# The second half of sixteen expert tiles' partitions holds the lower halves of the operands

## The edit

Tile 0 stays a full tile, tiles 1 to 16 are tiles of at most 64 rows, and the rest are full ones. In a half tile the upper halves of the 64 rows stand in columns 0 to 63 of the stationary operand (XH, AH) and their lower halves in columns 64 to 127, so that each step has two products, with WH and with WL. The lower half of the result is in partitions 64 to 127 of PSUM. For gate/up ScalarE copies it into the unused lower partitions of the bias operand BR, and the bias matmul, whose selector has a shifted identity there, adds it to the upper half. For down it is copied to LOWER and added by two matmuls with the shifted identity FOLD, in the next iteration, after which the result is kept and scattered. The product of the lower rows with WL, which the kernel before leaves out, comes with it.

The routing counts, for each expert, whether its last tile has at most 64 rows (experts 1 to 31), gives the first 16 such tiles the places 1 to 16, and sets the others behind them; this takes two running sums. The expert of each tile is now read from a matmul of the slot tables. Each loop over tiles is split into written-out bodies at the seams between kinds and two loops.

```diff
+HALF = P // 2
+
+
+HALVES = E // 2
+MAX_TILES = 1 + HALVES + T * TOPK // (HALF + 1)
...
+        def is_half(tile):
+
+            return 1 <= tile <= HALVES
...
+            def gu_chunk_half(at_chunk, k):
+
+                pe.wait_ge(lo_done, at_chunk + 1)
+                b = k % BUFS
+                for g in range(4):
+                    for n, ws in enumerate((WH, WL)):
+                        mm = pe.matmul(PS[:, 2 + g, :], XH[:, k, :], ws[:, b, g * 512:(g + 1) * 512],
+                                       start=(k == 0 and n == 0), stop=False, skip_group_check=True)
+                mm.then_inc(pe_chunk, 1)
+
+            def dn_chunk_half(at_chunk, q):
+
+                pe.wait_ge(lo_done, at_chunk + 1)
+                b = q % BUFS
+                for r in range(2):
+                    for g in range(2):
+                        o = r * D + g * 512
+                        for n, ws in enumerate((WH, WL)):
+                            mm = pe.matmul(PS[:, 6 + g, :], AH[:, 2 * q + r, :], ws[:, b, o:o + 512],
+                                           start=(q == 0 and r == 0 and n == 0), stop=False, skip_group_check=True)
+                mm.then_inc(pe_chunk, 1)
+
+            def fold_y(tile):
+                pe.wait_ge(fold_ready, 1)
+                pe.wait_ge(y_lower, tile)
+                for g in range(2):
+                    mm = pe.matmul(PS[:, 6 + g, :], FOLD[:], LOWER[:, g * 512:(g + 1) * 512], start=False, stop=True,
+                                   skip_group_check=True)
+                mm.then_inc(y_folded, 1)
...
+            def body(i, m):
+                before_half, half, next_half = (is_half(m + d) for d in (-1, 0, 1))
                 pe.wait_ge(gate_ready, i + 1)
                 pe.wait_ge(up_ready, i + 1)
                 pe.wait_ge(xl_ready, i + 2)
                 for k in range(GU):
-                    gu_chunk(i * CHUNKS + (GU + k), k)
+                    (gu_chunk_half if next_half else gu_chunk)(i * CHUNKS + (GU + k), k)
+                    if k == 1 and before_half:
+                        fold_y(i - 1)
                     if k == 3:
                         turn_act(i + 1)
-                pe.wait_ge(sel_ready, i + 2)
-                gu_bias()
+                if not next_half:
+                    pe.wait_ge(sel_ready, i + 2)
+                    if half:
+                        pe.wait_ge(lower_cleared, 1)
+                    gu_bias()
                 pe.wait_ge(al_ready, i + 1)
                 turn_rows(i + 3)
                 pe.wait_ge(y_kept, i + 1)
                 for q in range(DN):
-                    dn_chunk(i * CHUNKS + (2 * GU + q), q)
+                    (dn_chunk_half if half else dn_chunk)(i * CHUNKS + (2 * GU + q), q)
+                    if q == 0 and next_half:
+                        pe.wait_ge(sel_ready, i + 2)
+                        pe.wait_ge(gu_lower, i + 1)
+                        gu_bias()
+
+            for i in range(2):
+                body(i, i)
+            with pe.Fori(2, HALVES - 2) as i:
+                body(i, 2)
+            for i in range(HALVES - 2, HALVES + 2):
+                body(i, i)
+            with pe.Fori(HALVES + 2, last_tile) as i:
...
+            def keep_gu_lower(i):
+                act.wait_ge(pe_chunk, i * CHUNKS + (GU + GU))
+                act.activation(BR[HALF:P], PSF[HALF:P, 2 * 512:6 * 512], ACT.Copy).then_inc(gu_lower, 1)
+
+            def keep_y_lower(i):
+                act.wait_ge(pe_chunk, i * CHUNKS + (GU + CHUNKS))
+                act.activation(LOWER[HALF:P], PSF[HALF:P, 6 * 512:8 * 512], ACT.Copy).then_inc(y_lower, 1)
+
+            def keep_y_half(i):
+                act.wait_ge(y_folded, i)
+                act.wait_ge(y_free, i + 1)
+                act.wait_ge(weight_ready, i + 1)
+                act.activation(Y[0:HALF], PSF[0:HALF, 6 * 512:8 * 512], ACT.Copy, scale=WC[0:HALF, 0:1]).then_inc(y_kept, 1)
...
+            def body(i, m):
+                before_half, half, next_half, last_half = (is_half(m + d) for d in (-1, 0, 1, 2))
+                for k in range(4, 7):
                     hi(i, k)
-                keep_turned(i + 1)
-                for k in range(8, 12):
+                if before_half:
+                    keep_y_half(i - 1)
+                hi(i, 7)
+                keep_turned(i + 1, HALF if half else P)
+                for k in range(8, 11):
                     hi(i, k)
-                keep_gathered(i + 3)
-                sig(i + 2)
-                for k in range(12, 15):
-                    hi(i, k)
-                keep_y(i)
+                if next_half:
+                    keep_gu_lower(i)
+                hi(i, 11)
+                keep_gathered(i + 3, XH, HALF if last_half else P)
+                if not next_half:
+                    sig(i + 2)
+                hi(i, 12)
+                hi(i, 13)
+                if next_half:
+                    sig(i + 2, HALF)
+                hi(i, 14)
+                if half:
+                    keep_y_lower(i)
+                else:
+                    keep_y(i)
...
+            v.memset(NS, 0.0)
+            v.tensor_scalar(NB, CNT, float(HALF), None, ALU.is_gt)
             step(v.tensor_scalar(TL, CNT, 0.0, None, ALU.is_gt))
             for full in range(1, NT):
+                v.scalar_tensor_tensor(out=NB, in0=CNT, scalar=float(full * P + HALF), in1=NB, op0=ALU.is_gt, op1=ALU.add)
                 step(v.scalar_tensor_tensor(out=TL, in0=CNT, scalar=float(full * P), in1=TL, op0=ALU.is_gt, op1=ALU.add))
 
-            step(v.tensor_scalar(TL[:, 0:1], TL[:, 0:1], 1.0, None, ALU.max))
-            step(v.tensor_copy(TEND[0], TL))
-            k, n = 0, 1
-            while n < E:
-                v.tensor_copy(TEND[1 - k][:, 0:n], TEND[k][:, 0:n])
-                step(v.tensor_tensor(TEND[1 - k][:, n:E], TEND[k][:, n:E], TEND[k][:, 0:E - n], ALU.add))
-                k, n = 1 - k, 2 * n
-            tend = TEND[k]
-            step(v.tensor_tensor(TSTART, tend, TL, ALU.subtract))
+            def running(pair):
+                k, n = 0, 1
+                while n < E:
+                    v.tensor_copy(pair[1 - k][:, 0:n], pair[k][:, 0:n])
+                    step(v.tensor_tensor(pair[1 - k][:, n:E], pair[k][:, n:E], pair[k][:, 0:E - n], ALU.add))
+                    k, n = 1 - k, 2 * n
+                return pair[k]
+
+            step(v.tensor_tensor(NS[:, 1:E], TL[:, 1:E], NB[:, 1:E], ALU.subtract))
+            step(v.tensor_copy(SUMH[0], NS))
+            send = running(SUMH)
+            step(v.tensor_tensor(SE, send, NS, ALU.subtract))
+            step(v.scalar_tensor_tensor(out=ISH, in0=SE, scalar=float(HALVES), in1=NS, op0=ALU.is_lt, op1=ALU.mult))
+            v.tensor_scalar(NF[:, 0:1], TL[:, 0:1], -1.0, 0.0, ALU.add, ALU.max)
+            step(v.tensor_tensor(NF[:, 1:E], TL[:, 1:E], ISH[:, 1:E], ALU.subtract))
+            step(v.tensor_copy(SUMF[0], NF))
+            fend = running(SUMF)
+            step(v.scalar_tensor_tensor(out=BS, in0=fend, scalar=float(1 + HALVES), in1=NF, op0=ALU.add, op1=ALU.subtract))
+            step(v.scalar_tensor_tensor(out=YH, in0=SE, scalar=1.0, in1=NF, op0=ALU.add, op1=ALU.subtract))
+            v.tensor_scalar(TH, NF, float(P), None, ALU.mult)
+            step(v.tensor_tensor(DF, BS, YH, ALU.subtract))
+            v.memset(YH[:, 0:1], float(HALVES))
+            v.memset(TH[:, 0:1], float(P))
+            step(v.memset(DF[:, 0:1], float(-HALVES)))
+            v.tensor_scalar(LAST[0:1, 0:1], fend[0:1, E - 1:E], float(HALVES), None, ALU.add)
+
+            def each(a):
+                return a.unsqueeze(1).broadcast_to([P, NT, E])
+
             v.wait_ge(ranks_done, 2)
-            step(v.scalar_tensor_tensor(out=SLOT, in0=TSTART.unsqueeze(1).broadcast_to([P, NT, E]), scalar=float(P),
-                                        in1=PS[:, 7, 0:P].rearrange("p (t e) -> p t e", t=NT),
-                                        op0=ALU.mult, op1=ALU.add))
+            ranks = PS[:, 7, 0:P].rearrange("p (t e) -> p t e", t=NT)
+            v.scalar_tensor_tensor(out=SLOT, in0=each(YH), scalar=float(P), in1=ranks, op0=ALU.mult, op1=ALU.add)
+            step(v.tensor_tensor(FULLS, ranks, each(TH), ALU.is_lt))
+            step(v.scalar_tensor_tensor(out=FULLS, in0=FULLS, scalar=float(P), in1=each(DF), op0=ALU.mult, op1=ALU.mult))
+            step(v.tensor_tensor(SLOT, SLOT, FULLS, ALU.add))
...
-            step(v.tensor_copy(WHO[:, :, 1, :], WTS[:]))
+            v.tensor_copy(WHO[:, :, 1, :], WTS[:])
+            step(v.tensor_tensor(WHO[:, :, 3, :].rearrange("p (t j) i -> p t j i", t=NT),
+                                 INT[:].rearrange("p (t j) i -> p t j i", t=NT),
+                                 IF[:, :, 0:TOPK].unsqueeze(3).broadcast_to([P, NT, TOPK, 48]), ALU.mult))
...
-            step(v.tensor_tensor(TT, IOTA48.unsqueeze(2).broadcast_to([1, 48, E]), tend[0:1].unsqueeze(1).broadcast_to([1, 48, E]), ALU.is_ge))
```

(169 more changed lines are left out.)

44 lines of the change are left out of this document (22 added, 22 removed).

## What the kernel has to compute

```python
def moe_ffn(h, w_router, b_router, w_gate_up, b_gate_up, w_down, b_down):
    logits = h @ w_router + b_router
    top_logit, top_e = lax.top_k(logits, 4)
    weights = softmax(top_logit)
    # for each expert e, over the rows of h that chose it:
    gu = xb @ w_gate_up[e] + b_gate_up[e]          # 1024 x 2048
    gate = jnp.minimum(gu[:, :1024], 7.0)
    up = jnp.clip(gu[:, 1024:], -7.0, 7.0)
    act = (up + 1.0) * gate * jax.nn.sigmoid(1.702 * gate)
    y = act @ w_down[e] + b_down[e]                # 1024 x 1024
    # out[token] += y * weight of the (token, expert) pair
```

## Where the time went without the edit

| | before |
|---|---|
| median of 3 runs | 1649.37 us (1640.82 to 1649.82) |
| the profiled execution's own time | 1651.69 us |
| its span | 1650.0 us |
| granted TensorE clock, mean | 0.959 |
| TensorE matmuls busy | 1533.0 us (93%) |
| TensorE weight loads busy | 1188.1 us (72%) |
| VectorE busy | 1355.0 us (82%) |
| ScalarE busy | 995.9 us (60%) |
| GpSimd busy | 598.6 us (36%) |
| DMA bytes moved, mean rate | 497.24 MB, 301 GB/s |
| splits of a weight chunk (WH, WL) | 396 each, 33 tiles of 12 |

### Its profile

One profiled execution on the slowest core, in us unless ns is written; L12 is line 12 of the kernel. 1 busy time (PEld: TensorE's weight loads), 2 busy tenths in 40 slices (PEclk: granted clock), 3 DMA queues, 4 the chain that ended last, 5 costly groups with the idle time before them and its releaser, 6 DMA issues.

```text
span 1650.0 us, 19936 instructions
## 1 busy us (share of the span) xinstructions
PE 1533.0 (93%) x6640; PEld 1188.1 (72%) x6640; DVE 1355.0 (82%) x972; ACT 995.9 (60%) x786; POOL 598.6 (36%) x311
## 2 busy tenths in 40 slices
PE   3988888897699999999999999999999999999984
PEld 3654554445578888888888888888888888888862
DVE  5434356665879999999999999999999999999983
ACT  3142322502367777777777777777777777777761
POOL 1010000010315554455554445554445554445552
PEclk8999999997699999999999999999999999999996
DMA  9902113044589999999999999999999999999965
GB/s 382 349 11 77 51 51 131 7 159 179 193 313 350 368 381 356 387 377 393 387 377 370 377 387 385 369 376 366 379 379 385 367 386 363 378 382 382 381 232 134
DMA packets 108721, 497.24 MB, mean 301 GB/s; under 512 B 12876, under 2 KB 22968, under 8 KB 74844
## 3 DMA queue, kind: packets, MB, share of 16 engines
q1 hardware_dynamic: 97352, 466.18, 72.5%
q0 software_dynamic: 11024, 30.42, 7.8%
q10 hardware_dynamic: 324, 0.36, 0.1%
HBM read 482.21 MB, written 24.41 MB: 307 GB/s over the span
## 4 chain that ended last, share of the span: by engine, by line
PE 85%; DVE 6%; DMA 3%; ACT 2%; issue 2%; SPq 1%; POOL 1%; DVEq 0%; POOLq 0%; ACTq 0%
PE PS L715 44%; PE PS L727 21%; PE PS L510 3%; PE PS L667 3%; PE PS L734 2%; PE PS L706 2%; PE PS L742 2%; PE PS L605 2%; PE PS L516 2%; DMA MBC<-in_w_mod 1%; PE PS L563 1%; PE PS L575 1%; DMA acc<-Y,ROWC 1%; DMA AC<-acc 1%; DVE MT L1193 1%
## 5 line engine op out<-in xcount | busy, mean ns | idle before, releaser
L1336 DVE TENSOR_TENSOR WL<-RINGB,WH 128x2048 fp32r<-128x2048 f32 x396 | 968.3, 2482 | 67.2 <-ACT WH L938 66.4
L938 ACT ACTIVATE WH<-RINGB 128x2048 fp32r<-128x2048 f32 x396 | 756.1, 1918 | 273.2 <-PE PS L715 192.4
L715 PE MATMUL PS<-WH,XH 128*128 128x512 f32 x1024 | 402.4, 393 | 3.4 <-DVE UC L1345 3.4
L715 PE MATMUL PS<-WL,XH 128*128 128x512 f32 x1024 | 399.6, 390 | 0.0
L715 PE MATMUL PS<-WH,XL 128*128 128x512 f32 x1024 | 399.5, 390 | 0.0
L715 PEld LDWEIGHTS PS<-WH,XH 128*128 128x128 f32 x1024 | 193.0, 188 | 42.8 <-issue 3.8
L715 PEld LDWEIGHTS PS<-WL,XH 128*128 128x128 f32 x1024 | 192.8, 188 | 40.2
L715 PEld LDWEIGHTS PS<-WH,XL 128*128 128x128 f32 x1024 | 193.0, 189 | 39.0
L727 PE MATMUL PS<-WH,AH 128*128 128x512 f32 x528 | 209.4, 397 | 0.0
L727 PE MATMUL PS<-WL,AH 128*128 128x512 f32 x528 | 206.4, 391 | 0.0
L727 PE MATMUL PS<-WH,AL 128*128 128x512 f32 x528 | 205.9, 390 | 0.0
(11 more groups left out here) (270 smaller groups left out, 1490.2 us busy)
## 6 DMA issues: line engine op xcount, KB each, us to landing
RINGB<-in_w_gate_up SPq DMA_DIRECT2D x264, 1024.0 KB, 9.4
RINGB<-in_w_down SPq DMA_DIRECT2D x132, 1024.0 KB, 7.8
WIN<-in_w_in SPq DMA_DIRECT2D x3, 3072.0 KB, 24.5
MBC<-in_w_mod SPq DMA_DIRECT2D x4, 2048.0 KB, 19.8
MBR<-in_w_mod SPq DMA_DIRECT2D x8, 1024.0 KB, 17.4
MB<-in_w_mod SPq DMA_DIRECT2D x8, 1024.0 KB, 5.3
WOUT<-in_w_out SPq DMA_DIRECT2D x1, 4096.0 KB, 12.8
acc<-ZERO POOLq DMA_DIRECT2D x1, 2560.0 KB, 18.0
```

What stands on the lines that cost most here:

```text
L715: mm = pe.matmul(PS[:, 2 + g, :], xs[:, k, :], ws[:, b, g * 512:(g + 1) * 512], start=(k == 0 and n == 0), stop=False, skip_group_check=True)
L938: act.activation(WH[:, b, :], RINGB[:, slot, :], ACT.Copy).then_inc(hi_done, 1)
L1336: v.tensor_tensor(WL[:, b, :], RINGB[:, slot, :], WH[:, b, :].bitcast(F32), ALU.subtract).then_inc(lo_done, 1)
```

## A guess before measuring

VectorE, with some waiting for data, was to bound the half tiles at 32.9 us, saving 2.5 us 16 times: 1649 - 40 + 8 for routing = 1617, with transitions 1619 us; range 1597 to 1645 us.

## Timing with the edit

Change in run time: -0.92%.

The changed kernel takes 1632.13 us (median of 5, 1624.12 to 1634.32) against 1649.37 us before; the ratio is 0.9908, 95% interval 0.9883 to 0.9933. That is 17 us less by the medians (15 by the ratio), where 30 had been forecast. The profiled execution took 1632.13 us, its span is 1630.4 us.

A forecast was written before the change was run, and what follows sets the result against it.

The forecast's parts named there:

- That VectorE would take over from TensorE: Half tile of the expert loop: TensorE needs 25 us, VectorE sets the pace at 32.9 us with some waiting for data.
- residuals of 0.68 (0.65 said): VectorE in a half tile: two residuals shrink from 1.21 to about 0.65 us each, 1.3 us together.
- clips unchanged: VectorE in a half tile: two clips of 1.21 us stay, 2.4 us together.
- TensorE did have idle time: Half tiles: most of the 174 us of TensorE time removed with the third product turns into idle.
- the term of 12 x 2.45 us for the subtractions: VectorE in a half tile: twelve weight subtractions at the old average of 2.45 us, within a sum of 33.1 us.
- The DMA: Weight loads, 12.6 MB a tile: could go down to about 31 us, from stretches at 420 to 450 GB/s.
- The routing: Before the expert loop: two running sums and a later expert table add some 25 short VectorE steps, about 8 us.
- The two seams between full and half tiles: Expert loop: a little for transitions, taking the forecast from 1617 to 1619 us.
- The strongest way to the other side: Tile count: fewer than 16 small remainders, each an empty tile; two cost 66 us, 1685 us; slower by over 1% 0.14.

## Afterwards

### Why the prediction was right in direction and too large in size

**The main cause of the outcome.** A half tile is paced by VectorE at 34.18 us, against TensorE's 35.37 us in a full one, so 174 us of matmuls taken away gave 17 us. VectorE needs 12 x 2.28 = 27.4 us for the subtractions that make the lower halves of the weights, 2.4 for the clips, 1.4 for the residuals (the lower halves of the gathered rows and of the activations), and 4.2 us in which two subtractions wait for GpSimd's two long products (Y x gt2 and UC x SG); less some 1.3 us by which the records of neighbouring operations overlap, that is 34.1. With one more such product on GpSimd and nothing else, the kernel took 1663.34 us, 31 us more. With both of GpSimd's products cut to 16 of 1024 columns no subtraction was held up, single half tiles took 30.0 us, and the kernel 1614.61 us. With a third matmul product put back in each step of the half tiles it took 1658.66 us (35.83 us a half tile), so the missing matmuls alone are worth 26.5 us. With one of the two remaining matmul products taken away as well, thirteen of fourteen steady half tiles kept their 34.3 to 34.9 us, at a granted clock of 0.73; the kernel's median was not lower but higher, 1646.56 us.

**That VectorE would take over from TensorE** was right, and so were its parts: subtractions of 2.28 us, residuals of 0.68 (0.65 said), clips unchanged. TensorE did have idle time, and its granted clock fell from 1.00 to 0.90 in the half tiles (a mean between the levels of 2.4 and 1.2 GHz); this cost nothing.

**The step that failed: the term of 12 x 2.45 us for the subtractions.** The average of the old loop was carried over into the half tile. It held 2.4 us a tile of waiting for GpSimd's products. In the half tiles this waiting is 4.2 us: the subtractions took 319.3/124 = 2.58 us each in the measure in which 2.45 had been read, 1.5 us more a tile. So VectorE took 34.2 us where 32.9 was said, and the tile saved 1.2 us instead of 2.5. (The sum also counted overlaps of neighbouring records as time: VectorE's groups were added up to 775.5 of 800 us before the change, and its busy time there is 762.1, 33.7 us a tile and not 34.3.) Cutting both of GpSimd's products in the kernel before left its tile at 35.37 us, so in the old trace these waits were free and looked small.

Why the waiting grew: in the old loop part of a product ran in idle time of VectorE (0.86 us) or beside the residual, which reads PSUM (1.1 us). In the half tile the residual and the clips stand ahead of UC x SG, and Y x gt2 comes an iteration later, so both products meet subtractions that follow each other without a pause. It is not VectorE's lack of pauses as such: with the third matmul product put back TensorE set the pace, VectorE idled 1.3 us a tile, and the waits stayed at 4.4 us. That it is the new order of the work is what remains; no run with the old order in the half tiles shows it.

The Trainium skill, in SBUF — State Buffer, section "SBUF: two separate sides", calls the port pair of VectorE and GpSimd "an exclusive lock, not a bandwidth split", held for the whole instruction, and counts VectorE operations with two SBUF inputs among its users. The trace agrees: 4.48 us for a subtraction of 2.28 us that met a product, and in the kernel before 1.21 us, unchanged, for the residual with an operand in PSUM that met one.

**The DMA** was said to go down to about 31 us a tile, from rates of 420 to 450 GB/s in single microseconds. It was not the limit of the changed kernel, where ScalarE waited 7.1 us in 350 for the ring of weights. With GpSimd's products narrow and its small copies left out of the half tiles ScalarE waited 45 us, the DMA gave 397 GB/s over the 350 us, the half tile took 32.8 us and the kernel 1607.52 us, 25 us less than the changed one. Whether 32.8 us is its floor is not settled: with both products narrow and clearings on VectorE one execution took 1585.61 us, 29 us less than the profiled one of the same kernel with 32.99 us a half tile, which would be about 31 us a half tile (an estimate that puts all of the difference into the sixteen half tiles). The Trainium skill, in SBUF — State Buffer, section "A bandwidth-pool intuition that's wrong", gives about 358 GB/s between HBM and one core; here the measured rate is higher, and it is what counts.

**The routing** was put at 8 us; from the first operation of the expert choice to the first subtraction it took 23.7 us before and 27.3 us after, 3.6 us more. The stages ahead, which the change doesn't touch, ended 4.8 us earlier in the profiled execution, which is not the change's. In the loop, from the first subtraction of each tile, the changed kernel gained 19.0 us. The two seams between full and half tiles were allowed 2 us and cost 3.7 us. These two misses come to 2.7 us in the kernel's favour.

**The first half tile's gate/up part** runs in the iteration before its own and saved 5.7 us there, more than a steady half tile: it was not in the sum as a separate term.

**The strongest way to the other side**, fewer than sixteen experts whose last tile has at most 64 rows, and so empty tiles with all their weights to load, did not happen: both kernels make 396 subtractions, 33 tiles of 12.

Not settled: what lets GpSimd in at some ends of a subtraction and not at others. Clearings placed between the subtractions made no gap (the next subtraction started 0.01 us after the clearing did), so they don't tell; the trace shows only that the long copies end together with a subtraction.

### What to carry to other kernels

When work is taken from the engine that paces a loop, price the next engine operation by operation in the new order, not at its old average: waits that fell beside its pauses or beside operations that read PSUM can become whole. Look for what runs on GpSimd beside VectorE instructions with two SBUF operands, and count one whole wait for each long product. Then look at the engine or queue behind that one; here VectorE stood at 34.2 us a tile and the DMA not far behind, close below TensorE's old 35.4, and most of the 174 us had nowhere to go.

### What was unexpected of the hardware

VectorE can also keep GpSimd out. In one execution of the changed kernel a copy of one column took 13.24 us through six subtractions, where it takes 0.18 us alone; with both GpSimd products narrow one took 22.65 us. With the product Y x gt2 alone narrow such copies took up to 15.23 us, iterations of 32.2 us alternated with others of 39 to 40 us, and the kernel, 1645.50 us, was no faster than before the change, although fewer subtractions had to wait. Where both products were narrow and the copies were left out too, no iteration of the steady half tiles took more than 35.4 us.
